# Neighbourhood attention in blocks of 4 by 16 queries, with the next pair's projection between the blocks

**Trace summary.** The page is one execution under the profiler, slowest core; times in us unless marked ns, Lnnn a source line. Parts: engine busy times, 40 slices in busy tenths (PEclk is TensorE's granted clock), DMA queues, the critical chain, the costliest instruction groups (busy, mean ns, idle before and its releaser), DMA issues. The chain is left out here.

```text
span 2680.9 us, 27161 instructions
## 1 busy us (share of the span) xinstructions
PE 2375.9 (89%) x9468; PEld 1442.9 (54%) x9468; DVE 1179.0 (44%) x2317; ACT 714.0 (27%) x1718; POOL 656.9 (25%) x616
## 2 busy tenths in 40 slices
PE   4599999888899999999998773999999988999987
PEld 3255655555666666666666651444444454444443
DVE  4341532548777676767776741001212251211115
ACT  4131331433343444444444331000000001111110
POOL 0000000005454555454454620001111211231210
PEclk9799999999899999999999876999999989999999
DMA  4001000011101010111110004323022426888844
GB/s 178 32 24 39 15 23 15 8 59 36 40 24 48 24 48 25 48 36 40 33 48 24 23 18 184 108 72 114 16 67 87 164 95 242 336 330 312 316 187 192
DMA packets 67591, 249.87 MB, mean 93 GB/s; under 512 B 12144, under 2 KB 28848, under 8 KB 53904
## 3 DMA queue, kind: packets, MB, share of 16 engines
q1 hardware_dynamic: 57088, 231.49, 24.0%
q0 software_dynamic: 10384, 16.84, 1.7%
HBM read 230.36 MB, written 36.80 MB: 100 GB/s over the span
## 5 line engine op out<-in xcount | busy, mean ns | idle before, releaser
L823 PE MATMUL gdn_bank<-hT,gdn_w_head 128*128 128x347 f32 (+2 forms) x1408 | 497.3, 499 | 13.8 <-DMA gdn_w_head<-in_w_gdn 10.0
L823 PEld LDWEIGHTS gdn_bank<-hT,gdn_w_head 128*128 128x128 f32 x1408 | 268.0, 199 | 172.9 <-issue 66.2
L2088 PE MATMUL tail_bank<-tail_arena 128*128 128x512 f32 x544 | 243.5, 601 | 2.2 <-DVE tail_arena L1824 1.2
L1938 PE MATMUL tail_bank<-hT,tail_arena 128*128 128x512 f32 x512 | 223.8, 595 | 0.0
L1396 POOL TENSOR_TENSOR gdn_inverse_T_side<-gdn_inverse_T,con 128x512 f32<-128x512 f32 x96 | 158.9, 1658 | 258.4 <-DVE gdn_inverse_T L1282 197.3
L518 PE MATMUL na_bank<-hT,na_w_qkv 128*128 128x512 f32 x384 | 183.6, 617 | 15.5 <-DMA na_w_qkv<-in_w_na 13.6
L1387 POOL TENSOR_TENSOR gdn_M_level_T<-gdn_M_T,con 128x512 f32<-128x512 f32 x112 | 160.2, 1432 | 133.9 <-DVE gdn_M_T L1251 105.4
L2088 PEld LDWEIGHTS tail_bank<-tail_arena 128*128 128x128 f32 x544 | 102.3, 193 | 119.8 <-issue 119.8
L1938 PEld LDWEIGHTS tail_bank<-hT,tail_arena 128*128 128x128 f32 x512 | 97.5, 191 | 120.9 <-issue 120.9
L1681 DVE SCALAR_TENSOR_TENSOR tail_arena<-tail_arena,tail_bank 128x512 f32<-128x512 f32 x32 | 20.6, 684 | 298.4 <-PE tail_bank L1956 298.4
L1444 POOL COPY gdn_meta_k_v<-gdn_k_q 128x16 f32<-128x16 f32 x16 | 3.1, 224 | 575.5 <-DVE gdn_k_q L1189 575.5
(11 more groups left out here) (348 smaller groups left out, 3968.0 us busy)
## 6 DMA issues: line engine op xcount, KB each, us to landing
tail_arena<-in_w_gate_up SPq DMA_DIRECT2D x34, 2048.0 KB, 7.8
tail_arena<-in_w_down SPq DMA_DIRECT2D x34, 1024.0 KB, 11.1
gdn_w_head<-in_w_gdn SPq DMA_DIRECT2D x32, 512.0 KB, 3.9
tail_arena<-in_w_merge SPq DMA_DIRECT2D x16, 1024.0 KB, 5.1
tail_arena<-in_w_merge SPq DMA_DIRECT2D x16, 768.0 KB, 4.5
gdn_decay_rows<-s_rows SPq DMA_DIRECT2D x8, 1024.0 KB, 5.1
gdn_decay_tiles<-s_rows SPq DMA_DIRECT2D x128, 64.0 KB, 3.4
tail_arena<-s_y SPq DMA_DIRECT2D x8, 1024.0 KB, 11.8
```

Source lines behind the costliest of these rows:

```text
L823: ins = pe.matmul(abank(n)[:, 0:hi - lo], w[:, ld % 2, c, :], hT[:, c, lo:hi], start=(c == 0), stop=(c == DC - 1))
L1938: ins = pe.matmul(bank[q][:, :], w_gate[:, DC * q + c, :], hT[:, c, META + HALF * k:META + HALF * k + HALF], start=(c == 0), stop=(c == DC ...
L2088: ins = pe.matmul(bank[2 + b % 2][:, :], xT[:, b % 2, c, :], w_up[b % RING][:, c, :], start=(c == 0), stop=(c == DC - 1))
```

**Starting point.**

| | before |
|---|---|
| median of 3 runs | 2669.83 us (2666.18 to 2670.89) |
| the profiled execution's own time | 2682.64 us |
| its span in the trace | 2680.9 us |
| TensorE busy in the span | 2375.9 us (89%) |
| VectorE / ScalarE / GpSimd busy | 1179.0 / 714.0 / 656.9 us |
| mean granted TensorE clock | 0.951 |
| first and last TensorE work of neighbourhood attention | from 108 us to 532 us |
| one of its four pairs | 106 us |

**Reference program.**

```python
q_r, k_blk, v_blk = ...            # one grid row of queries; the 8 grid rows of its window
s_win = einsum('bqhd,bikhd->bhqik', q_r, k_blk) * scale
s_win = where(col_mask, s_win + bias, -inf)        # 16 of 64 columns stay; bias by row and column distance
s_meta = einsum('bqhd,bmhd->bhqm', q_r, km) * scale
p = softmax(concatenate([s_meta, s_win], -1))
o = einsum(p_meta, vm) + einsum(p_win, v_blk)
```

**Patch.** A block is now 4 grid rows by 16 columns of queries, two heads, and its keys are a strip of 32 columns by 8 rows (the outermost blocks) or 12 rows (the two inner ones): 256 or 384 keys and 16 meta keys, in one bank and under one bias tile that also has zeros for the meta keys. Values are turned per strip. The values of four blocks go to one bank, with one meta product of 512 columns. Weights, bias, queries, keys, value tiles and outputs have two buffers each; the projection of pair p + 1 is cut in 8 pieces of 347 or 512 columns, and half a piece (four of its eight products) follows each block of pair p. The bias is now laid out by 96 transfers for each pair (16 partitions, 8 runs of 32 numbers each), half from SyncE's queue and half from GpSimd's, after GpSimd has set the tile to -1e30. The loops over pairs are unrolled. In the diff below only added and kept lines of the core stand; the removed ones are in the listing above.

```diff
+    put("colmask", np.stack([np.tile(np.where(inside, 0.0, -BIG)[16 * k:16 * k + 16, STRIP[k]:STRIP[k] + 32], (8, 1))
+                             for k in range(4)], 1))
...
+N_BLK = 16
+STRIP = (0, 8, 24, GRID_W - 32)
+KEY_ROW = (0, 0, 4, 8)
+KEY_ROWS = (8, 12, 12, 8)
+WINDOW = 32
+SPAN = META + 12 * WINDOW
+BIAS_AT = (0, META + 8 * WINDOW, META + 8 * WINDOW, 2 * META + 20 * WINDOW)
+BIAS_W = 3 * META + 28 * WINDOW
+LAG = 3
...
+        THIRD = -(-L // 3)
+        thirds = [(THIRD * k, min(THIRD, L - THIRD * k)) for k in range(3)]
+        V_ROWS = ((0, 5), (5, 5), (10, 6))
+        v_thirds = [(META * (r > 0) + GRID_W * r, META * (r == 0) + GRID_W * n) for r, n in V_ROWS]
+        PIECES = [(2,) + t for t in v_thirds] + [(1,) + t for t in thirds] + [(0, META, HALF), (0, META + HALF, HALF)]
+        NP = len(PIECES)
+        w = sb("w_qkv", [P, 2, DC, 3, P])
+        bias = sb("bias", [P, 2, 4, BIAS_W])
+        qb = sb("q_blocks", [P, 2, N_BLK, P])
+        kT = sb("kT", [P, 2, L])
+        vT = sb("vT_strips", [P, 4, ROWS, WINDOW])
+        vTm = sb("vT_meta", [P, META])
+        vt = sb("v_tiles", [P, 2, 1 + N_BLK, P])
+        s_ = sb("scores", [P, 4, SPAN])
+        nm = sb("minus_max", [P, 4])
+        sm = sb("exp_sum", [P, 4])
+        rs = sb("one_over_sum", [P, 4])
+        pt = sb("probs_T", [P, 8, 12 * WINDOW])
+        ptm = sb("probs_meta_T", [META, 2, 4, P])
+        on = sb("o_heads", [P, 2, SEQ])
...
+        def cells(n):
+            b = n % N_BLK
+            return b // 4, b % 4, KEY_ROWS[b // 4] * WINDOW
+        def bias_parts(p, half):
+            for kind, r0, k0 in ((0, 0, 0), (1, 4, 0), (3, 12, 8)):
+                for qr in range(4):
+                    q = r0 + qr
+                    start = min(max(q - KR // 2, 0), ROWS - KR)
+                    at = BIAS_AT[kind] + META + (start - k0) * WINDOW
+                    for c in range(4):
+                        a = NDH * half + 16 * qr
+                        yield (bias[a:a + 16, p % 2, c, at:at + KR * WINDOW].rearrange("p (r k) -> p r k", k=WINDOW),
+                               io["bias"][p, NDH * half + 16 * c:NDH * half + 16 * c + 16, start - q + KR - 1:start - q + 2 * KR - 1,
+                                          STRIP[c]:STRIP[c] + WINDOW])
+        N_PARTS = 3 * 4 * 4
+        def bias_load(eng, p, half):
+            eng.wait_ge(bias_zero, 2)
+            if p >= 2:
+                eng.wait_ge(biased, N_BLK * (p - 1))
+            for dst, src in bias_parts(p, half):
+                eng.dma_start(dst, src).then_inc(bias_in[half][p % 2], 16)
         @block.sync
         def _(sp):
             def weights(p):
+                if p >= 2:
+                    sp.wait_ge(proj, NP * (p - 1))
+                sp.dma_start(w[:, p % 2, :, :, :], io["w_na3"][p, :, :, :, :]).then_inc(w_in[p % 2], 16)
+            def out(p):
+                sp.wait_ge(o_in, 4 * p + 4)
+                sp.dma_start(io["ona"][p, :, :], on[:, p % 2, :]).then_inc(ona_out[p % 2], 16)
             weights(0)
+            bias_load(sp, 0, 0)
+            weights(1)
+            bias_load(sp, 1, 0)
+            for p in range(NPAIR):
+                if p + 2 < NPAIR:
+                    weights(p + 2)
+                    bias_load(sp, p + 2, 0)
+                out(p)
+            for k in range(2):
+                sp.wait_ge(ona_out[k], 16 * NPAIR // 2)
+        @block.gpsimd
+        def _(g):
+            g.memset(bias[:, :, :, :].rearrange("p k c n -> p (k c n)"), -BIG).then_inc(bias_zero, 1)
+            g.wait_ge(bias_zero, 1)
+            for kind in (0, 1, 3):
+                ins = g.memset(bias[:, :, :, BIAS_AT[kind]:BIAS_AT[kind] + META].rearrange("p k c n -> p (k c) n"), 0.0)
+            ins.then_inc(bias_zero, 1)
+            for p in range(NPAIR):
+                bias_load(g, p, 1)
...
+            def piece(p, i, half):
+                m, a, n = PIECES[i]
+                e = NP * p + i
+                if half == 0:
+                    if i == 0:
+                        pe.wait_ge(w_in[p % 2], 16 * (p // 2) + 16)
+                    if e >= 2:
+                        pe.wait_ge(piece_in, e - 1)
+                for c in range(4 * half, 4 * half + 4):
+                    ins = pe.matmul(bank[6 + e % 2][:, 0:n], w[:, p % 2, c, m, :], hT[:, c, a:a + n], start=(c == 0), stop=(c == DC - 1))
+                if half:
                     ins.then_inc(proj, 1)
+            def turn_v(p, g):
+                pe.wait_ge(piece_in, NP * p + 3)
+                pe.wait_ge(vt_in, 5 * p + g)
+                if g == 0:
+                    pe.transpose(bank[5][0:META, 0:P], vTm[:, :], ident).then_inc(v_turned, 1)
+                    return
+                for c in range(4):
+                    ins = pe.transpose(bank[5][:, P * c:P * c + P], vT[:, c, 4 * (g - 1):4 * g, :].rearrange("p r k -> p (r k)"), ident)
+                ins.then_inc(v_turned, 1)
+            def score(n):
+                p = n // N_BLK
+                r, c, w_ = cells(n)
+                pe.wait_ge(piece_in, NP * p + 7 + r // 2)
+                if n >= 2:
+                    pe.wait_ge(biased, n - 1)
+                keys = kT[:, p % 2, META:L].rearrange("p (r c) -> p r c", c=GRID_W)
+                q = qb[:, p % 2, n % N_BLK, :]
+                pe.matmul(bank[n % 2][:, 0:META], q, kT[:, p % 2, 0:META], start=True, stop=True, skip_group_check=True)
+                pe.matmul(bank[n % 2][:, META:META + w_], q, keys[:, KEY_ROW[r]:KEY_ROW[r] + KEY_ROWS[r], STRIP[c]:STRIP[c] + WINDOW],
+                          start=True, stop=True, skip_group_check=True).then_inc(scored, 1)
+            def turn_p(n):
+                r, c, w_ = cells(n)
+                pe.wait_ge(normed, n + 1)
+                if n >= 2:
+                    pe.wait_ge(pt_in, n - 1)
+                for j in range(w_ // P):
+                    pe.transpose(bank[2 + n % 2][:, P * j:P * j + P], s_[:, n % 4, META + P * j:META + P * j + P], ident)
+                pe.transpose(bank[2 + n % 2][0:META, 3 * P:4 * P], s_[:, n % 4, 0:META], ident).then_inc(p_turned, 1)
+            def values(G):
+                p, r = G // 4, G % 4
+                pe.wait_ge(pt_in, 4 * G + 4)
+                pe.wait_ge(vt_in, 5 * p + 5)
+                if G:
+                    pe.wait_ge(o_in, G)
+                pe.matmul(bank[4][:, :], vt[0:META, p % 2, 0, :], ptm[:, G % 2, :, :].rearrange("m c q -> m (c q)"), start=True, stop=False,
+                          skip_group_check=True)
+                for c in range(4):
+                    for j in range(KEY_ROWS[r] // 4):
+                        ins = pe.matmul(bank[4][:, P * c:P * c + P], vt[:, p % 2, 1 + 4 * (KEY_ROW[r] // 4 + j) + c, :],
+                                        pt[:, 4 * (G % 2) + c, P * j:P * j + P], start=False, stop=True, skip_group_check=True)
+                ins.then_inc(pv, 1)
+            for i in range(NP):
+                piece(0, i, 0)
+                piece(0, i, 1)
+                if i >= 3:
+                    turn_v(0, i - 3)
+            for n in range(NB + LAG + 2):
+                if n < NB:
+                    score(n)
+                if LAG <= n < NB + LAG:
+                    turn_p(n - LAG)
+                if n >= LAG + 4 and (n - LAG) % 4 == 0:
+                    values((n - LAG) // 4 - 1)
+                p, t = n // N_BLK + 1, n % N_BLK
+                if p < NPAIR:
+                    piece(p, t // 2, t % 2)
+                    if t % 2 and t >= 7:
+                        turn_v(p, (t - 7) // 2)
...
+            def piece(p, i):
+                m, a, n = PIECES[i]
+                e = NP * p + i
+                src = bank[6 + e % 2]
+                act.wait_ge(proj, e + 1)
+                if m == 2:
+                    if p:
+                        act.wait_ge(v_turned, 5 * p)
+                    r, rows = V_ROWS[i]
+                    if i == 0:
+                        act.activation(vTm[:, :], src[:, 0:META], ACT.Copy)
+                    grid = src[:, n - GRID_W * rows:n].rearrange("p (r c) -> p r c", c=GRID_W)
+                    for c in range(4):
+                        ins = act.activation(vT[:, c, r:r + rows, :], grid[:, :, STRIP[c]:STRIP[c] + WINDOW], ACT.Copy)
+                    ins.then_inc(piece_in, 1)
+                elif m == 1:
+                    if p >= 2:
+                        act.wait_ge(scored, N_BLK * (p - 1))
+                    act.activation(kT[:, p % 2, a:a + n], src[:, 0:n], ACT.Copy).then_inc(piece_in, 1)
+                else:
+                    if i == NP - 2:
+                        act.wait_ge(q_zero, 1)
+                    half = i - (NP - 2)
+                    grid = src[:, :].rearrange("p (r q c x) -> p r q c x", r=2, q=4, c=4)
+                    for r in range(2):
+                        for h in range(2):
+                            rows = slice(NDH * h, NDH * h + NDH)
```

(89 more changed lines are left out.)

76 lines of the change are left out of this document (26 added, 50 removed).

**Predicted.** TensorE was taken to bound the kernel: 50 us of projection, three pairs at 81 and a last at 38 give 331 us for 425, 94 less; after the bias wait, net about 76 less: 2594 us, range 2570 to 2640.

**After the run.** The edit saved 3.9% of the run time.

| | before | after |
|---|---|---|
| median | 2669.32 us (2666.18 to 2670.89, 4 runs) | 2562.04 us (2560.48 to 2572.74, 4 runs) |
| profiled execution, its span | 2682.64, 2680.9 us | 2572.74, 2571.0 us |
| TensorE busy | 2375.9 us | 2289.4 us |
| first projection to the last value product of neighbourhood attention | 423.8 us | 318.0 us |

The ratio is 0.9608, with a 95% interval of 0.958 to 0.9636: 107 us less. In the two profiled executions the stage gives 105.8 us; what runs before it takes 107.7 us where 108.2 stood, and what runs behind it 2145.3 us where 2148.9 stood.

What follows compares the result with a forecast made beforehand.

Steps and rivals of the forecast that it cites:

- three pairs with a projection between the blocks: Attention stage, first three pairs: each costs 106 - 25.5, about 81 us, with the next pair's projection interleaved.
- stage: Neighbourhood attention: 331 us where 425 stood, before the first blocks' wait of 15 to 20 us for the bias.
- TensorE bounds the stage: Last pair before the change: TensorE busy 98.5 of 106 us, so the saving must come from TensorE's work.
- The work taken away is 25.5 us a pair: Each pair: 21 us from scores, window transposes, value products and meta value product; 4.7 from the projection's separate meta-key products.
- None of the 7 us of idle time is counted, against strided operands: Each pair: whatever of TensorE's idle 7 us the interleaved projection fills comes on top, uncounted in about 81 us.
- The first projection takes 50 us, as before: Start of the attention stage: one projection runs ahead of the blocks, 50 us as before.
- The bias holds up the first blocks by 15 to 20 us: First pair: bias there about 65 us after stage start, masks add 5; blocks begin 15 to 20 us after the projection.
- The strongest way to slower: Bias transfers: 2 us an issue; first blocks wait 50 us longer, third and fourth pairs 40 each; about 2705 us.
- The last pair takes 38 us: End of the stage, blocks alone: VectorE (about 2 us a block) and TensorE nearly tie, 38 us.

**Why the prediction was wrong, step by step.**

The direction was right and the gain too small: 76 us forecast, 107 measured, the time 8 us below the range of 2570 to 2640. The main cause of the measured gain: TensorE bounds this stage, and the change both takes work from it and leaves it nothing to wait for. A middle pair had been 106 us with 98.5 us of TensorE work; it is now 75.8 us with 75.8 us of work. That is 22.7 us less work and 7.5 us less idle time. The row of the third pair before (the second has the same 98.51; columns as in the row of a stretch: busy PE, PEld, DVE, ACT, POOL, granted clock, DMA share, GB/s):

```profile
320.20:426.20 106.00, 98.51 (x449) 60.85 (x450) 40.84 (x114) 30.50 (x79) 0.00 (x0) 1.00 0.07 24
```

Each half was undone by itself, the second in part. With the projection in one piece between the pairs the kernel took 2605.9 us, 37 us more than the changed kernel; with window scores and window turns issued twice, which put 13.0 of the 22.7 us a pair back, it took 2607.9 us, 39 us more. (Both distances are by the ratio to the kernel before, 0.9746 and 0.9753 against 0.9608, as the kernel before itself took 2673.1 us beside these two and 2669.3 us beside the changed kernel.)

| term of the sum | forecast | measured |
|---|---|---|
| projection ahead of the first blocks | 50 us | 45.4 us |
| three pairs with a projection between the blocks | 3 x 81 = 243 us | 71.8 + 75.8 + 75.8 = 223.4 us |
| last pair, blocks alone | 38 us | 49.2 us |
| wait for the first bias | 15 to 20 us | 0 |
| stage | 346 to 351 us | 318.0 us |

From the middle of the forecast these terms differ by 4.6 + 19.6 + 17.5 - 11.2 = 30.5 us: three were too high, and the last pair's, too low, hid part of it.

- *TensorE bounds the stage.* Right: no idle time at all in three pairs, and 13.0 us of repeated work lengthened a pair from 75.8 to 88.8 us.
- *The work taken away is 25.5 us a pair* (21 in the blocks, 4.7 in the projection). Nearly right: 22.7. Scores fell by 4.0 and not 6.2 us (16.5 to 12.5), turns by 3.0 (3.8), value products by 8.5 (6.9), the meta value product by 3.2 (3.9). The scores were scaled by their columns, and they don't follow them in proportion: one of 512 columns kept TensorE busy 1.03 us, one of 384 0.89 and one of 256 0.68 (66.0 / 64, 7.1 / 8 and 5.4 / 8).
- *None of the 7 us of idle time is counted, against strided operands.* This step failed most: all of the idle time went, and strided reads cost nothing that shows. A pair was forecast at 106 - 25.5; had the sum started from the 98.5 us of busy time, it would have been 73 to 76. The first pair, still without a predecessor's tail, took 71.8 us. In all this term was 20 us too high.
- *The first projection takes 50 us, as before.* It took 45.4: the 4.7 us of the 16-column products for the meta keys, which the forecast took off the later pairs, go here too, since those columns now belong to the pieces.
- *The bias holds up the first blocks by 15 to 20 us.* This step failed too, by its size. The issue time was taken from GpSimd's indirect transfers (1.0 us, and 7.4 us to land); these direct ones, 128 runs of 128 bytes, took 0.53 and 2.0 us, and GpSimd's clearing of the tile (6.4 us, from 101.0 us) was over when the stage began at 107.7 us. The first masks ran at 139.5 us, 32 us into the stage and not 65; the projection ended at 153 us. The mechanism is real: with all 96 transfers of a pair on GpSimd's queue the masks started at 165.9 us, TensorE idled 9.8 us and the kernel took 2582.1 us. The Trainium skill, "DMA: Bandwidth & Descriptors", section "Rules for kernel authors", says that spreading transfers over issuing engines saves only issue time; the 25 us by which the masks came later with one queue, counted from the start of each stage, agree with it, as 48 issues of 0.53 us are 25 us. The same page, section "Anatomy of one DMA — SWDGE (gpsimd) path", puts the fixed cost of a transfer issued by GpSimd at about 2.0 us; the median of 2.0 us to landing over that run's 384 bias transfers agrees, but the last 13 before its first masks took 6.1 us, beside a 1.5 MB load of weights.
- *The strongest way to slower* (an issue of 2 us) needed four times the issue time that was measured, 0.53 us.
- *The last pair takes 38 us.* Wrong by 11 us the other way. It was summed from VectorE's work, at 2 us a block, as if it always had work; VectorE was busy 26.4 of the 49.2 us. In the trace the next scores stand behind 8 or 12 value products in TensorE's order, VectorE idles 2.2 to 3.2 us at each of the first three such bursts and 6.6 us at the fourth, and TensorE's granted clock falls (stretch, busy PE, PEld, DVE, ACT, POOL, granted clock, DMA share, GB/s):

```profile
407.00:411.00 4.00, 3.07 (x20) 1.99 (x18) 3.79 (x13) 3.35 (x12) 0.00 (x0) 1.00 0.01 2
411.00:414.00 3.00, 2.87 (x8) 1.53 (x8) 0.62 (x3) 1.11 (x5) 0.00 (x0) 0.59 0.00 0
414.00:418.00 4.00, 4.00 (x20) 4.00 (x20) 0.00 (x0) 0.00 (x0) 0.00 (x0) 0.50 0.00 0
```

And two bursts of 12 products, with VectorE's copy behind the second (start, duration; idle before and its releaser in brackets):

```profile
402.47 2.94 PE L613 MATMUL na_bank<-na_probs_T,na_v_tiles 128*128 128x128 f32 x24
...
412.77 5.49 PE L613 MATMUL na_bank<-na_probs_T,na_v_tiles 128*128 128x128 f32 x24
...
418.29 0.85 DVE L756 COPY na_o_heads<-na_bank 64x256 f32<-64x256 f32 x2 [6.64 <-PE na_bank L613]
```

TensorE is busy 3.07 of 4.0 us up to 411 us; from there the clock is 0.59, then 0.50, that is 1.2 GHz, and 12 value products take 5.5 us where 2.9 stood at 402 us. Of the pair's 49.2 us 5.8 are idle time, and the mean clock of 0.90 accounts for at most 4.9 more (49.2 x 0.10, an estimate). With the value products of four blocks not in one burst but a quarter behind each of the next four blocks this pair took 42.2 us, with a clock of 0.98. The Trainium skill, "TensorE: Matmul & The Clock Gate", section "HAM oscillation — how this bites in real kernels", describes matmul groups that start at the lower clock after each wait for a transfer. Here the waits are for VectorE and ScalarE, none over 0.9 us in the last pair, and not every group behind one is slow: of that pair's five bursts the fourth (5.5 us for 2.9) and the fifth (3.5 us for 2.05) met the lower clock. When the projection stood in one piece between the pairs, the clock over a pair's blocks was 0.88 or 0.89 in the first three pairs and 0.93 in the last.

Putting the 13.0 us of work back costs just that in each of three pairs, and 2.2 us in the last. That the projection in one piece costs 12.8 us a pair, although idle time had been only 7.5 us, has to do with the new blocks: alone they took 45.0 us for what is 32.2 us of work between the pieces, 6.4 us of it idle time and 6.4 us longer busy time, at a clock of 0.89, where the sixteen grid rows of before had taken 57 us with 51.1 busy, at 1.00. Much of this comes from the bursts of value products: with these in quarters, and the projection still in one piece, the blocks took 36.7 us with 32.5 busy, at a clock of 1.00, and the kernel 2581.4 us.

**What to carry to other kernels.**

Where an engine bounds a stage and the change gives it independent work for its waits, sum the new stage from its busy time, not from the old time less the savings, and then check each stretch that has no such work (here the last pair) by itself. When work is taken from TensorE, ask whether what is left still keeps it busy: in the blocks alone, 6.4 us of idle time came with as much longer busy time, most of which the lower clock can account for. A burst of products ahead of the next tile's first product starves the engines behind it; spread it over the following tiles. Take a transfer's issue time from one of the same kind, and look at what large load may run beside the last one that is waited for.

**What the runs showed of the hardware that was not expected.**

- More work took hardly more time: with its window scores and turns issued twice, some 13 us of work in the other pairs, the last pair took 51.4 us for 49.2. Its idle time fell from 5.8 to 1.1 us and its busy time rose only from 43.4 to 50.3 us, while the granted clock stayed at 1.00 and did not fall to 0.90, which is worth at most 4.9 us (an estimate, 49.2 x 0.10).
- GpSimd issues a direct transfer of 128 runs of 128 bytes in 0.528 us and an indirect one of 128 entries in 1.0 us. The profile page counts 6,144 packets more on GpSimd's queue than before (16,528 for 10,384), which is 32 for each of the 192 direct transfers.
- A small transfer beside a large one lands late: the 16 KB bias transfers took 1.9 to 2.0 us to land, and the last 13 of the first pair 6.1 us when a 1.5 MB load of weights, 8.9 us long, was under way (all on GpSimd's queue); in the changed kernel GpSimd's last six took 6.5 us beside such a load of 7.7 us. The first masks waited for them.
- The short bias transfers beside the matmuls left no mark on TensorE: the three pairs during which they move (12 to 25 us of GpSimd's issuing in each) have no idle time and a clock of 1.00.
- Reading the keys in strips of 32 out of 64 columns costs TensorE nothing that shows: a repeated score product of 320 such columns on average took 8.7 / 16 = 0.54 us, a projection product of 320 adjacent columns 4.6 / 8 = 0.58 us.
